# A linear layer's scan: scores inside a chunk by rows of 32 keys, with narrow products only on the diagonal

### Which function is being tuned?

```python
def gla_scan(q, k, v, g, s0):
    ...
    def step(S, xs):
        qc, kc, vc, gc = xs
        b = jnp.cumsum(gc, axis=2)
        o_inter = jnp.einsum('bhck,bhkv->bhcv', qc * jnp.exp(b), S)
        diff = b[:, :, :, None, :] - b[:, :, None, :, :]
        decay = jnp.exp(jnp.where(causal, diff, -jnp.inf))
        a = jnp.einsum('bhik,bhjk,bhijk->bhij', qc, kc, decay)
        o = o_inter + jnp.einsum('bhij,bhjv->bhiv', a, vc)
        ...
```

### Which lines change?

The keys of a chunk are now taken in four blocks of 32. For all queries behind a block, the block's keys are decayed to the block's last key and the queries from there on, so that one product per block (three a chunk, with 96, 64 and 32 queries against 32 keys) gives all scores below the diagonal blocks. Inside a diagonal block the two sets of 16 queries keep their own narrow products: the first has 16 keys, the second 32. A chunk then has 11 products (22 records) in place of 8 (16 records), with 288 key columns in place of 576. The products write to the accumulator rows of their own keys, 32 j onward, instead of all starting from row 0. Exponents per head fall from 2,304 to 1,920 a partition. GpSimd now also multiplies the queries of the wide products in. Order of the steps and semaphores are the same.

```diff
--- before.py
+++ after.py
@@ -38,7 +38,6 @@
 TAU = 16.0
 RANK = 16
 SUB = 16
-NSUB = 128 // SUB
 HD = 64
 KV, GQ = 4, 4
 PAST = 1024
@@ -58,7 +57,10 @@
 LAG = 3
 ROPED = {0, 1, 4, 5, 8, 9}
 KV_FIRST, KV_LAST = (0, 1, 2, 3, 4, 5, 8, 9), (6, 7, 10, 11)
-KOFF = [TT * SUB * (s * (s + 1) // 2) for s in range(NSUB + 1)]
+BLK = 2 * SUB
+NBK = 128 // BLK
+KFIRST, KSECOND, KOFFD = 0, NP // 2, NP // 2 + NP
+QOFFD = [KOFFD + TT * BLK * (NBK - 1) + TT * BLK * sum(NBK - 1 - b for b in range(j)) for j in range(NBK)]
 
 
 DOWN_HOME = 0, 1, 3, 2
@@ -187,7 +189,17 @@
         qe2 = carve("qe", 2 * NP).rearrange("p (s t) -> p s t", s=2)
         qp2 = carve("qp", 2 * NP).rearrange("p (s t) -> p s t", s=2)
         kd2 = carve("kd", 2 * NP).rearrange("p (s t) -> p s t", s=2)
-        kp2 = carve("kp", 2 * KOFF[-1]).rearrange("p (s t) -> p s t", s=2)
+        kp2 = carve("kp", 2 * 2304)[:, 0:2 * QOFFD[-1]].rearrange("p (s t) -> p s t", s=2)
+        blocks32 = lambda a: a.rearrange("p (b j) -> p b j", j=BLK)
+        chunk_blocks = lambda a: a.rearrange("p (c b j) -> p c b j", c=TT, b=NBK)
+
+        def decay_tiles(h):
+
+            tile = kp2[:, h % 2, :]
+            return (tile[:, KFIRST:KSECOND].rearrange("p (b j) -> p b j", j=SUB),
+                    tile[:, KSECOND:KOFFD].rearrange("p (b j) -> p b j", j=BLK),
+                    tile[:, KOFFD:QOFFD[0]].rearrange("p (c b j) -> p c b j", c=TT, b=NBK - 1),
+                    [tile[:, QOFFD[j]:QOFFD[j + 1]].rearrange("p (c i) -> p c i", c=TT) for j in range(NBK - 1)])
         grank = carve("grank", T)[0:RANK, :]
         gw2 = carve("gw2", GH * DK)[0:RANK, :]
         wgr = carve("wgr", DC * RANK).rearrange("p (c n) -> p c n", n=RANK)
@@ -927,11 +939,14 @@
             def decay_keys(h):
                 pool.wait_ge(dif_exp, h + 1)
                 pool.wait_ge(gz_ready, 2 * GH)
-                for s in range(NSUB):
-                    w = SUB * (s + 1)
-                    part = kp2[:, h % 2, KOFF[s]:KOFF[s + 1]].rearrange("p (c j) -> p c j", c=TT)
-                    keys = gk[:, h, 0:NP].rearrange("p (c j) -> p c j", c=TT)[:, :, 0:w]
-                    last = nc.gpsimd.tensor_tensor(part, part, keys, ALU.mult)
+                first, second, before, queries = decay_tiles(h)
+                keys = blocks32(gk[:, h, 0:NP])
+                nc.gpsimd.tensor_tensor(first, first, keys[:, :, 0:SUB], ALU.mult)
+                nc.gpsimd.tensor_tensor(second, second, keys, ALU.mult)
+                nc.gpsimd.tensor_tensor(before, before, chunk_blocks(gk[:, h, 0:NP])[:, :, 0:NBK - 1, :], ALU.mult)
+                for j in range(NBK - 1):
+                    q = gq[:, h, 0:NP].rearrange("p (c i) -> p c i", c=TT)[:, :, BLK * (j + 1):128]
+                    last = nc.gpsimd.tensor_tensor(queries[j], queries[j], q, ALU.mult)
                 last.then_inc(kp_ready, 1)
 
 
@@ -1891,12 +1906,18 @@
                                         ALU.subtract)
                 nc.vector.tensor_tensor(kd2[:, h % 2, :].rearrange("p (c j) -> p c j", c=TT),
                                         c3[:, :, 127:128].to_broadcast([128, TT, 128]), c3, ALU.subtract)
-                for s in range(NSUB):
-                    w = SUB * (s + 1)
-                    ref = SUB * s + SUB // 2 - 1
-                    part = kp2[:, h % 2, KOFF[s]:KOFF[s + 1]].rearrange("p (c j) -> p c j", c=TT)
-                    last = nc.vector.tensor_tensor(part, c3[:, :, ref:ref + 1].to_broadcast([128, TT, w]),
-                                                   c3[:, :, 0:w], ALU.subtract)
+                first, second, before, queries = decay_tiles(h)
+                keys, by_chunk = blocks32(cum[:, h, 0:NP]), chunk_blocks(cum[:, h, 0:NP])
+                nc.vector.tensor_tensor(first, keys[:, :, SUB // 2 - 1:SUB // 2].to_broadcast([128, NP // BLK, SUB]),
+                                        keys[:, :, 0:SUB], ALU.subtract)
+                ref = SUB + SUB // 2 - 1
+                nc.vector.tensor_tensor(second, keys[:, :, ref:ref + 1].to_broadcast([128, NP // BLK, BLK]), keys, ALU.subtract)
+                nc.vector.tensor_tensor(before, by_chunk[:, :, 0:NBK - 1, BLK - 1:BLK].to_broadcast([128, TT, NBK - 1, BLK]),
+                                        by_chunk[:, :, 0:NBK - 1, :], ALU.subtract)
+                for j in range(NBK - 1):
+                    i = BLK * (j + 1)
+                    last = nc.vector.tensor_tensor(queries[j], c3[:, :, i:128], c3[:, :, i - 1:i].to_broadcast([128, TT, 128 - i]),
+                                                   ALU.subtract)
                 last.then_inc(dif_ready, 1)
 
             def decay_keys(h):
@@ -2732,13 +2753,17 @@
                     mm(ps[:, 0, :], identb, zerosb, start=True, stop=False, skip_group_check=True)
                     if h == 0:
                         mm(ps[:, 1, :], identb, zerosb, start=True, stop=False, skip_group_check=True)
+                    first, second, before, queries = decay_tiles(h)
                     for c in range(TT):
-                        for s in range(NSUB):
-                            w = SUB * (s + 1)
-                            i0 = 128 * c + SUB * s
-                            last = mm(ps[0:w, 0, i0:i0 + SUB], kp2[:, h % 2, KOFF[s] + w * c:KOFF[s] + w * c + w],
-                                      qp2[:, h % 2, i0:i0 + SUB], start=False, stop=c == TT - 1 and s == NSUB - 1,
-                                      skip_group_check=True)
+                        for j in range(NBK - 1):
+                            mm(ps[BLK * j:BLK * j + BLK, 0, 128 * c + BLK * (j + 1):128 * c + 128], before[:, c, j, :],
+                               queries[j][:, c, :], start=False, stop=False, skip_group_check=True)
+                        for keys, i in ((first, 0), (second, SUB)):
+                            for j in range(NBK):
+                                i0 = 128 * c + BLK * j + i
+                                last = mm(ps[BLK * j:BLK * j + i + SUB, 0, i0:i0 + SUB], keys[:, NBK * c + j, :],
+                                          qp2[:, h % 2, i0:i0 + SUB], start=False, stop=c == TT - 1 and i > 0,
+                                          skip_group_check=True)
                     last.then_inc(fu, 1)
                 elif what == "u":
```

### What did one profiled run look like?

How to read it: one execution, slowest core, us unless ns; L and a number is a source line. 1 busy time by engine, 2 the same in 40 slices (tenths; PEclk the granted TensorE clock), 3 DMA queues, 4 the chain that set the end, 5 groups by cost and what they waited for, 6 DMA issues and landing times.

```text
span 1806.2 us, 33444 instructions
## 1 busy us (share of the span) xinstructions
PE 1679.8 (93%) x13607; PEld 1556.5 (86%) x13615; DVE 1109.1 (61%) x1654; ACT 825.5 (46%) x1371; POOL 443.4 (25%) x376
## 2 busy tenths in 40 slices
PE   7999988999999998999798799798988999999997
PEld 6989867999999997999788798576765999999997
DVE  6070366776767676476677764776623686767673
ACT  4252254452625352333455554677753352626261
POOL 4344225100000002444222221587922200000000
PEclk9999679999999999999999899799999999999999
DMA  4212122312313132241321210001285132222221
GB/s 179 94 48 94 50 100 97 140 51 91 141 47 139 56 131 101 93 142 47 118 94 60 94 60 1 1 2 48 80 341 234 68 120 94 94 94 98 88 93 48
DMA packets 26149, 170.15 MB, mean 94 GB/s; under 512 B 2154, under 2 KB 13978, under 8 KB 16234
## 3 DMA queue, kind: packets, MB, share of 16 engines
q1 hardware_dynamic: 23434, 133.31, 19.9%
q0 software_dynamic: 2592, 35.13, 5.2%
HBM read 156.26 MB, written 12.17 MB: 93 GB/s over the span
## 4 chain that ended last, share of the span: by engine, by line
PE 74%; DVE 12%; ACT 9%; issue 3%; POOL 1%; DMA 0%; ACTq 0%; DVEq 0%; SPq 0%; PEldq 0%
PE slot L2891 19%; PE slot L2656 16%; PE slot L2820 14%; PE slot L3008 3%; PE slot L2843 3%; PE slot L2625 2%; PE slot L2739 2%; ACT phase L1696 2%; PE slot L3016 2%; PE slot L2986 1%; PE slot L3102 1%; PE slot L3146 1%; DVE xt_rest L2385 1%; PE slot L3117 1%; PE slot L3090 1%
## 5 line engine op out<-in xcount | busy, mean ns | idle before, releaser
L2820 PE MATMUL slot<-h_high,w_high 128*128 128x260 f32 x784 | 222.3, 284 | 1.7 <-DVE normed_x L2191 1.7
L2820 PE MATMUL slot<-h_high,w_rest 128*128 128x260 f32 x784 | 221.8, 283 | 0.0
L2820 PE MATMUL slot<-h_rest,w_high 128*128 128x260 f32 x784 | 221.6, 283 | 0.0
L2891 PE MATMUL slot<-u_high,w_high 128*128 128x260 f32 x1024 | 206.9, 284 | 0.0
L2891 PE MATMUL slot<-u_rest,w_high 128*128 128x260 f32 x1024 | 205.9, 283 | 0.0
L2891 PE MATMUL slot<-u_high,w_rest 128*128 128x260 f32 x1024 | 205.6, 282 | 0.0
L2891 PEld LDWEIGHTS slot<-u_high,w_rest 128*128 128x128 f32 x1024 | 158.0, 189 | 0.0
L2891 PEld LDWEIGHTS slot<-u_high,w_high 128*128 128x128 f32 x1024 | 157.5, 189 | 0.4
L2891 PEld LDWEIGHTS slot<-u_rest,w_high 128*128 128x128 f32 x1024 | 157.8, 188 | 0.0
L1012 POOL TENSOR_TENSOR pw_rest<-weights,pw_high 128x1024 fp32r<-128x1024 f32 x18 | 43.3, 2408 | 442.3 <-ACT pw_high L1332 425.8
L1070 POOL TENSOR_SCALAR phase<-phase 128x128 f32<-128x128 f32 (+3 forms) x128 | 141.4, 1121 | 39.6 <-DVE phase L1806 39.5
(11 more groups left out here) (453 smaller groups left out, 4572.6 us busy)
## 6 DMA issues: line engine op xcount, KB each, us to landing
weights<-in_wt SPq DMA_DIRECT2D x47, 2048.0 KB, 8.0
weights<-in_state SPq DMA_DIRECT2D x2, 2048.0 KB, 8.2
out<-weights SPq DMA_DIRECT2D x2, 2048.0 KB, 8.4
weights<-in_w SPq DMA_DIRECT2D x2, 2048.0 KB, 9.1
out<-phase SPq DMA_DIRECT2D x6, 512.0 KB
x_rows<-residual SPq DMA_DIRECT2D x1, 2080.0 KB, 6.7
residual<-x_rows SPq DMA_DIRECT2D x1, 2080.0 KB, 10.6
phase<-in_x_prompt SPq DMA_DIRECT2D x2, 1024.0 KB, 6.6
```

What stands on the lines that cost most here:

```text
L2820: last = mm(bank, weights[w][:, KH * half + k, :], h_part[m][:, of_h, k, :], start=start and k == 0 and w == 0 and m == 0, stop=k == KH - ...
L2891: last = mm(ps[:, a, 0:HT], w[:, k, :], m[:, k, HT * a:HT * a + HT], start=k == 0 and w is high and m is x_high, stop=k == DC - 1 and w is ...
```

### How fast was the old version?

| what | value |
|---|---|
| time, median of 3 runs | 1805.86 us (1805.64 to 1810.64) |
| span of the profiled execution | 1806.2 us |
| TensorE busy | 1679.8 us, 93% of the span |
| VectorE busy | 1109.1 us, 61% |
| ScalarE busy | 825.5 us, 46% |
| GpSimd busy | 443.4 us, 25% |
| mean granted TensorE clock | 0.963 of full speed |
| score products (L2739) | 256 records, from 196.6 to 269.3 us |

### What was expected?

The scan's chain of waits was taken to run through TensorE's score products, bound by weight loading. Bursts 10.5 us shorter, less about 1 us of waiting for ScalarE, left 9.5 us saved: 1796.5 us, range 1789 to 1805.

### Faster or slower?

Change in run time: -1.4%.

The changed kernel takes 1783.08 us, median of 4 runs (1780.58 to 1783.89), against 1806.91 us (1805.64 to 1810.64) for the kernel before: ratio 0.9861, 95% interval 0.9846 to 0.9876, or 22 to 28 us less. (Ratios here are the recorded ones, and not quite the quotients of the two medians, which would be 0.9868.) The profiled execution spans 1782.0 us, 24.2 us less than the one before.

The account below looks back on a forecast made before the run.

Parts of the forecast that it names:

- a saving of 10.5 us in the four bursts of score products: Scan, TensorE: at the old bursts' clocks the four bursts come to 6.0, 4.7, 5.6 and 5.6 us, 10.5 us less.
- about 1 us given back as a wait: Scan, after the second head: TensorE will wait about 1 us for ScalarE, which the long burst hid.
- The term that failed first: Score bursts: 88 records a head, 25 ns and two cycles a loaded column, about 4.1 us at full clock, 6.0 at half.
- overlap to the streaming of the wide products: Score bursts: wide products stream up to 96 queries but overlap on different column groups; 64 narrow ones fill only 6.2 us.
- The clock was taken over from the old bursts: Score bursts: the new bursts were priced at the old bursts' granted clocks, giving 6.0, 4.7, 5.6 and 5.6 us.
- 83 ns a record at full clock and 141 at half: Old score bursts, split by clock: about 83 and 141 ns a record, so 25 ns fixed and 139 cycles of 2.4 GHz.
- The exponents and decays were called off the chain: ScalarE and GpSimd: 1,920 elements instead of 2,304, said to lie off the chain of waits.
- The rival to the other side: Score bursts: about 128 cycles a record whatever its width, half clock; 9.4 us a head, kernel near 1811 us; no separate chance.

### Why was the prediction wrong in its size?

The forecast was 1796.5 us with a range of 1789 to 1805; the kernel took 1783.08. The forecast came from a saving of 10.5 us in the four bursts of score products and about 1 us given back as a wait. The direction and the place were right, four steps were not.

- **The main cause of the measured outcome** is that the four bursts of score products fell from 32.45 to 6.09 us. Each product used to write accumulator rows from 0 on, with up to 128 keys as its weights. Now no product has more than 32, and neighbours write different groups of 32 rows, which are different column groups of TensorE, where both loads and products overlap. Each half of this was measured. With the old products only cut into pieces of 32 keys and spread over those rows, a burst took 1.96 us at full clock and the kernel 1792.59 us. With the new products ordered so that neighbours hit the same rows a burst took 3.08 us against 1.28, and the kernel 1787.06 us. So at the end either half alone (the second one with the new decays) brings well over half of the gain, and the two do not add up.
- **The term that failed first:** the new burst was priced as 88 records, each 25 ns and two cycles a loaded column, one after the other: 4.1 us at full clock, 10.5 us saved in all. Measured were 1.28 us at full clock and 26.4 us saved. The prediction granted overlap to the streaming of the wide products, and had the rows for it (64 narrow products of 469 ns in 6.2 us), but kept the weight loads serial. Even with neighbours on the same rows a burst took 3.08 us, so the price of a record was too high as well. The Trainium skill, "TensorEngine Tiling (Array Packing)", section "Key Properties", says that different tiles can load weights and multiply in parallel. The 15 ns between records on different column groups, against 35 ns on the same one, agree with it. "TensorE: Matmul & The Clock Gate" of the Trainium skill, section "Why this matters for your kernels", gives 2.38 times for three products of 32 columns on different column groups, each 512 wide. Here 3.08 to 1.28 us is 2.4 times, but for four groups and products 16 to 96 wide, so nothing rests on the closeness of the two figures.
- **The clock was taken over from the old bursts.** They ran at 0.50 to 0.73 of full clock; three of the four new ones ran at 1.00 and the fourth at 0.50. The prediction split the old bursts into 83 ns a record at full clock and 141 at half; worked again from the same bursts the first figure comes out between 83 and 90 ns. At that price the old bursts would have taken 21 to 23 us at full clock, so some 10 to 11 of the 26.4 us are clock. This is an estimate; no run held the clock fixed. The first old burst, 9.04 us at 0.50, did not bring the clock down itself: it had fallen at 194.6 us, two microseconds before the burst began.
- **The exponents and decays were called off the chain.** Ahead of the scan, where they sit among the input projections, they are on it: from the first to the last product of the values TensorE took 62.7 us before and 60.1 us after. The same 62.6 and 60.1 us return in every kernel with the old and the new decays. GpSimd multiplies the decays of the first head in 7.5 us instead of 8.6, and only then splits the next weights of the values. TensorE waits for GpSimd and ScalarE in these products fell from 3.3 to 2.2 us, and from 82 to 146 us the granted clock was 1.00 in place of 0.97. The first score product comes 3.4 us earlier after the first product of the values. The prediction had read the chain only from 188 us on.
- **The wait for ScalarE was named but undersized:** about 1 us was given back for it, and the trace shows 10.5 us, 4.65 after the second burst and 5.84 after the third. With the exponentials moved behind ScalarE's emptying of the transposed keys these waits vanished. Others took part of their place, the granted clock in the scan was 0.93 instead of 0.84, and the kernel took 1776.09 us.
- **The rival to the other side,** a floor of about 128 cycles a record, is refuted by 15 ns a record (36 cycles of 2.4 GHz).

In sum, between the first score product and the output projection 26.4 us were saved in the bursts, 10.5 came back as waits for ScalarE, and some 3.6 were won elsewhere, for instance the first state products at 1.99 us instead of 3.78 with the clock up: 19.5 us. TensorE's own account of that stretch agrees: 29.7 us less busy, 10.2 us more idle. With the 3.4 us ahead of the scan that makes 22.9, against 23.8 between the medians. The misses did not all point one way: the bursts saved 15.9 us more than forecast, and the wait took back 9.5 us more.

### What carries over to other kernels?

Read for every small product which output rows it writes before pricing it. Here the same products started 35 ns a record apart when neighbours wrote the same 32 rows and 15 ns when they moved over rows 0, 32, 64 and 96. Cutting the wide products into 32-column pieces alone brought a burst of 7.0 to 9.0 us (clock 0.73 and 0.50) down to 1.96 us, though it more than doubled the records; in another of the four bursts TensorE stood still for 4.07 us. When a burst shrinks, look at what the other engines were doing beneath it: their order was made for the long burst, and here that cost 10.5 us of waiting. And compare busy time and granted clock before you credit a change with a shorter wait: with the exponentials moved, 6.9 of the 10.3 us won in the scan were busy time at a higher clock.

### What did the hardware show unasked?

Plain f32 records started 12 to 15 ns apart on TensorE while a load's record lasted 92 to 157 ns and a product's 176 to 369. A product is two records, so that is 24 to 29 ns a product.

The three new bursts that began at full clock (195.8, 200.8 and 227.4 us, 1.28 to 1.32 us each) ended at full clock. The three old ones that did, at 211.8, 240.9 and 261.5 us, saw it fall to 0.50 after 3.3, 1.4 and 1.3 us. But clocks fell in waits too. In the kernel before it was at half two microseconds before the first burst, while TensorE waited 2.43 us for VectorE; in the changed kernel the same wait of 2.42 us left it at full. There it fell 0.6 us after the wait of 4.65 us, and 2.5 us into the wait of 5.84 us. The state products right after that second wait took 3.78 us, and 1.99 where the clock was full. The clock was back at 1.00 from 242 to 245 us and down again before the fourth burst at 247.6. What decides between these cases no run here shows.
